# One-hots of four tokens by two VectorE operations, gates stored four tokens innermost

### Which function is being tuned?

```python
def peer_ffn(xn, w_q, sub_keys, u_tab, v_tab):
    # b, s, d -> t = b * s tokens; q: (t, 8 heads, 2, 128)
    sub_scores = jnp.einsum('thcd,hckd->thck', q, sub_keys).astype(jnp.float32)
    vals, ids = lax.top_k(sub_scores, PEER_TOPK)              # 16 of 128 keys, twice per head
    cand = vals[:, :, 0, :, None] + vals[:, :, 1, None, :]
    top_sc, pos = lax.top_k(cand.reshape(t, PEER_HEADS, PEER_TOPK * PEER_TOPK), PEER_TOPK)
    i1 = jnp.take_along_axis(ids[:, :, 0], pos // PEER_TOPK, axis=-1)
    i2 = jnp.take_along_axis(ids[:, :, 1], pos % PEER_TOPK, axis=-1)
    eid = (i1 * PEER_N_KEYS + i2).reshape(t, PEER_HEADS * PEER_TOPK)
    gate = jax.nn.softmax(top_sc, axis=-1).reshape(t, PEER_HEADS * PEER_TOPK)
    # for each token t and each of its 128 slots k:
    #   out[t] = sum_k gate[t, k] * gelu(u_tab[eid[t, k]] . x[t]) * v_tab[eid[t, k]]
```

### What was edited?

VectorE's eight operations on a group of four tokens (two per token, each with the token's slot values as a scalar per partition) become two: one `is_equal` of two tensors over 4 x 2 x 128 elements, and one product over the 4 x 128 elements of the second one-hots. The slot values come from `slotK` and `slotG`, in bf16, in which ScalarE writes each value twice side by side; VectorE reads them as pairs, repeated 64 times. Between the comparison and the product VectorE waits for its own result. ScalarE fills the new tensors with three copies per block where it had one. The gate eviction reads PSUM with four tokens innermost (a stride of 128 elements) and writes them next to each other into `gst`, where it read PSUM in order and wrote with a stride of 128 elements; the contents of `gst` are the same.

```diff
--- before.py
+++ after.py
@@ -239,7 +239,9 @@
     gst = [sb(S + 32 * KB * i, "gst%d" % i, [128, 128], BF16) for i in range(2)]
     hot = [sb(MISC + 2 * KB * i, "hot%d" % i, [4, 2, 128], BF16) for i in range(2)]
     hot.append(sb(T + 8 * KB, "hot2", [4, 2, 128], BF16))
-    slotT = [sb(MISC + 4 * KB + 1536 * i, "slotT%d" % i, [3, 128]) for i in range(2)]
+
+    slotK = [sb(MISC + 4 * KB + 1536 * i, "slotK%d" % i, [128, 2, 2], BF16) for i in range(2)]
+    slotG = [sb(MISC + 5 * KB + 1536 * i, "slotG%d" % i, [128, 2], BF16) for i in range(2)]
     pack = sb(MISC + 7 * KB, "pack", [3, 128], BF16)
     eidx = sb(MISC + 7 * KB + 768, "eidx", [2, 128], I32)
     iota = sb(MISC + 8 * KB + 768, "iota", [128], BF16)
@@ -973,7 +975,10 @@
                         if n >= 2:
                             act.wait_ge(hot_made.sem, hot_made.at((n - 2, 31)))
                         act.wait_ge(*B.filled(key))
-                        act.copy(out=slotT[n % 2], in_=psum[7][:, 0:384].rearrange("p (a b) -> p a b", a=3)
+                        for c in range(2):
+                            act.copy(out=slotK[n % 2][:, :, c, :],
+                                     in_=psum[7][:, c * 128:c * 128 + 128].unsqueeze(2).to_broadcast([128, 128, 2]))
+                        act.copy(out=slotG[n % 2], in_=psum[7][:, 256:384].unsqueeze(2).to_broadcast([128, 128, 2])
                                  ).then_inc(B.emptied(key)[0])
                     else:
                         j = key[2]
@@ -982,8 +987,8 @@
                         if j == 0 and n >= 2:
                             act.wait_ge(gate_sent[n % 2].sem, gate_sent[n % 2].at(n - 2))
                         act.wait_ge(*B.filled(key))
-                        act.copy(out=gst[n % 2][:, :, 4 * j:4 * j + 4].rearrange("p i t -> p t i"),
-                                 in_=psum[B.bank(key)][:, :].rearrange("p (t i) -> p t i", t=4)
+                        act.copy(out=gst[n % 2][:, :, 4 * j:4 * j + 4],
+                                 in_=psum[B.bank(key)][:, :].rearrange("p (t i) -> p i t", t=4)
                                  ).then_inc(B.emptied(key)[0])
 
         def second_pass():
@@ -1311,12 +1316,15 @@
                 dve.wait_ge(*B.emptied(("tr", n)))
             if k >= NHOT:
                 dve.wait_ge(*B.filled(("G", (k - NHOT) // 32, (k - NHOT) % 32)))
-            for t in range(4):
-                ab, c = hot[k % NHOT], slice(4 * j + t, 4 * j + t + 1)
-                dve.tensor_scalar(out=ab[:, t, 0, :], in0=iota, scalar1=slotT[n % 2][:, 0, c], scalar2=None,
-                                  op0=ALU.is_equal)
-                oh = dve.tensor_scalar(out=ab[:, t, 1, :], in0=iota, scalar1=slotT[n % 2][:, 1, c],
-                                       op0=ALU.is_equal, scalar2=slotT[n % 2][:, 2, c], op1=ALU.mult)
+            ab, ts = hot[k % NHOT], slice(4 * j, 4 * j + 4)
+            pairs = ab.rearrange("p t c (i d) -> p (t c) i d", d=2)
+            own(dve.tensor_tensor(out=pairs, in0=iota.rearrange("p (i d) -> p i d", d=2).unsqueeze(1)
+                                  .to_broadcast([128, 8, 64, 2]),
+                                  in1=slotK[n % 2][:, ts].rearrange("p t c d -> p (t c) d").unsqueeze(2)
+                                  .to_broadcast([128, 8, 64, 2]), op=ALU.is_equal))
+            second = ab[:, :, 1, :].rearrange("p t (i d) -> p t i d", d=2)
+            oh = dve.tensor_tensor(out=second, in0=second, in1=slotG[n % 2][:, ts].unsqueeze(2)
+                                   .to_broadcast([128, 4, 64, 2]), op=ALU.mult)
             oh.then_inc(hot_made.up((n, j)))
 
         def first_pass():
```

### What did one profiled run look like?

One profiled execution on the slowest core, in us unless ns is written; L12 is line 12 of the kernel. 1 busy time (PEld: TensorE's weight loads), 2 busy tenths in 40 slices (PEclk: granted clock), 3 DMA queues, 4 the chain that ended last, 5 costly groups with the idle time before them and its releaser, 6 DMA issues.

```text
span 3445.5 us, 45196 instructions; the slowest of 8 cores (3422.6 to 3445.5 us)
## 1 busy us (share of the span) xinstructions
PE 2994.1 (87%) x15480; PEld 1436.2 (42%) x15480; DVE 1575.5 (46%) x4183; ACT 1397.7 (41%) x1595; POOL 162.0 (5%) x257
## 2 busy tenths in 40 slices
PE   3777799998889899978888897886879999999998
PEld 2333344444445444434444343442334444444443
DVE  2545455555444312668767867842012222222224
ACT  4556555555024332577787777774100000000002
POOL 0000000000000000000000000000000000000000
PEclk9889999999899999999999999998889999999999
DMA  8554575757864834547765775679864776557734
GB/s 178 86 88 75 72 102 77 101 80 98 151 110 74 158 83 81 101 88 127 127 115 105 132 132 91 124 132 213 170 194 100 172 171 159 119 139 171 174 80 138
DMA packets 306652, 420.86 MB, mean 122 GB/s; under 512 B 156288, under 2 KB 231040, under 8 KB 289152
## 3 DMA queue, kind: packets, MB, share of 16 engines
q0 software_dynamic: 121952, 223.36, 42.1%
q1 hardware_dynamic: 184480, 194.61, 21.1%
HBM read 557.40 MB, written 83.89 MB: 186 GB/s over the span
## 4 chain that ended last, share of the span: by engine, by line
PE 60%; DVE 17%; DMA 9%; ACT 7%; issue 6%; SPq 1%; DVEq 1%; ACTq 0%; POOL 0%; POOLq 0%
PE ps L558 57%; DMA act_d<-hs 5%; DVE hot L1318 3%; DVE hot L1316 3%; DMA grow<-gate_d 2%; DMA wmq<-w_xqT 1%; PE ps L565 1%; DVE xc L1110 1%; DVE scr L1242 1%; PE ps L737 1%; SPq L1533 1%; DVE vals L1240 1%; DVE vals L1250 1%; ACT xna L803 1%; PE ps L681 1%
## 5 line engine op out<-in xcount | busy, mean ns | idle before, releaser
L558 PE MATMUL ps<-xnT,ut 128*128 128x512 bf16 x4096 | 956.4, 390 | 47.8 <-ACT hs L957 34.0
L558 PE MATMUL ps<-vt,wch 128*128 128x512 bf16 x4096 | 885.8, 379 | 22.2 <-DVE wch L1344 19.7
L985 ACT CAST gst<-ps 128x512 bf16<-128x512 f32 x256 | 617.7, 2494 | 35.5 <-PE ps L737 35.5
L558 PEld LDWEIGHTS ps<-xnT,ut 128*128 128x128 bf16 x4096 | 401.2, 100 | 512.3 <-issue 99.9
L558 PEld LDWEIGHTS ps<-vt,wch 128*128 128x128 bf16 x4096 | 400.9, 98 | 507.0 <-issue 25.0
L558 PE MATMUL ps<-xnT,w 128*128 128x512 bf16 x2048 | 457.2, 381 | 3.4 <-ACT kTm L788 1.5
L1364 DVE TENSOR_TENSOR hacc<-ps,hacc 128x512 f32<-128x512 f32 x256 | 174.5, 690 | 550.2 <-PE ps L558 550.2
L993 ACT ACTIVATE junkv<-hacc 128x2048 bf16<-128x2048 f32 x8 | 15.3, 1908 | 891.0 <-DVE hacc L1364 891.0
L1316 DVE TENSOR_SCALAR hot<-iota,slotT 128x128 bf16<-128x128 bf16 x1024 | 254.5, 248 | 167.7 <-PE ps L737 133.6
L957 ACT ACTIVATE hs<-ps 128x512 bf16<-128x512 f32 x256 | 167.6, 658 | 373.8 <-PE ps L558 243.7
L1318 DVE TENSOR_SCALAR hot<-iota,slotT 128x128 bf16<-128x128 bf16 x1024 | 314.7, 307 | 0.3
(11 more groups left out here) (191 smaller groups left out, 2321.7 us busy)
## 6 DMA issues: line engine op xcount, KB each, us to landing
ut<-peer_u POOLq DMA_DIRECT2D x128, 512.0 KB, 6.8
vt<-peer_v POOLq DMA_DIRECT2D x32, 2048.0 KB, 15.1
act_d<-hs SPq DMA_DIRECT2D x128, 256.0 KB, 6.2
gate_d<-gst SPq DMA_DIRECT2D x8, 4096.0 KB, 40.2
wch<-act_d SPq DMA_DIRECT2D x8, 4096.0 KB, 30.4
grow<-gate_d SPq DMA_DIRECT2D x32, 1024.0 KB, 12.2
w<-w_ret POOLq DMA_DIRECT2D x24, 1024.0 KB, 14.2
xs<-xw SPq DMA_DIRECT2D x16, 1024.0 KB, 6.7
```

What stands on the lines that cost most here:

```text
L558: mm = pe.matmul(dst, lhsT=lhsT, rhs=rhs, start=i == 0, stop=i == last)
L985: act.copy(out=gst[n % 2][:, :, 4 * j:4 * j + 4].rearrange("p i t -> p t i"), in_=psum[B.bank(key)][:, :].rearrange("p (t i) -> p t i", t= ...
```

### How long did it take before?

| | us |
|---|---|
| median of 3 runs | 3526.01 |
| lowest, highest of the 3 | 3441.41, 3615.85 |
| the profiled execution, its own time | 3447.03 |
| its span, slowest core (all cores 3422.6 to 3445.5) | 3445.5 |
| TensorE busy | 2994.1 (87%) |
| VectorE busy | 1575.5 (46%) |
| ScalarE busy | 1397.7 (41%) |

### Faster or slower?

New time over old: 0.9728, so faster.

The kernel after the change takes 3347.57 us in the median (3343.09 to 3396.38, 4 runs). Against the kernel before the ratio is 0.9728, 95% interval 0.970 to 0.9756: 2.7% faster. The ratio leaves out executions in which the cores of a die ran at a lower granted clock throughout, of which the medians still hold some (before: median 3483.71 us, lowest 3437.95). The forecast was 3360 us.

The account below looks back on a forecast made before the run. The prediction held the first PEER pass only partly bound by TensorE, which also waited for VectorE's one-hots and ScalarE's gate eviction. Sum: 3447 - 75 (one-hots) - 20 (eviction) + 10 (stores) = 3362, predicted 3360 us, range 3310 to 3435.

Parts of the forecast that it names:

- VectorE would be relieved by 0.5 us or more per group of four tokens: First PEER pass: eight operations occupy at most 2.2 us per group, the two new ones an estimated 1.1 us.
- the paired slot values keep the rate of a bf16 product of two tensors (0.56 ns an element): VectorE's new operations: pairs keep 0.56 ns an element; otherwise one element per cycle, 1.9 us a group, time about 3500 us.
- 70 to 80 us of the 103.6 us of waiting for one-hots would come back: First pass: gate products waited 103.6 us for VectorE's one-hots; 70 to 80 us of it was expected back.
- the forecast's 75 us for VectorE: The amount subtracted in the sum for the one-hot wait, expected to shrink by 70 to 80 us.
- the eviction would fall to about 1.0 us and be worth 20 us: ScalarE's gate eviction, 2494 ns: contiguous writes bring it near 1.0 us, saving perhaps 20 of 29.7 us of waiting.
- The three small copies of slot values, put at a few us: ScalarE, per block: three small copies replace one and cost a few us in all.
- the stores of activations stay and cost 10 us of the gain: ScalarE's 95.5 us wait for activation stores stays; a faster pass loads the queues more, taking 10 us off the gain.
- the 29.7 us that the forecast took for ScalarE's slowness: First pass: the gate products' wait for ScalarE's gate eviction, of which perhaps 20 us was expected back.

### Why was the prediction right?

**The main cause.** The first pass of the PEER layer became about 95 us shorter, because TensorE waited less for its two helpers, VectorE, which makes the one-hots, and ScalarE, which evicts the gates. Neither helper was the limit by itself. With the new one-hots alone, the kernel fell from about 3439 to 3389 us (two executions); with the new eviction alone, to 3403 us (three executions, ratio 0.9894, interval 0.9833 to 0.9956); with both, to 3346 us. From the first gate eviction to the last the traces give 984.2 us before, 932.9 with the one-hots alone, 936.3 with the eviction alone and 891.2 with both: 51.3 and 47.9 us of a joint 93.0.

**That VectorE would be relieved by 0.5 us or more per group of four tokens.** The sign was right, the size too high. The forecast took the busy sum of the eight old operations, 2.2 us, as an upper bound, and estimated 1.1 us for the new ones. The timelines show 1.55 us from the start of the first to the next instruction before and 1.14 after, a relief of 0.41 us. The new side was estimated well in sum (comparison 691 ns, product 425 ns, against estimates of 0.6 and 0.3 us plus 0.2 for starts and the wait between them), since the wait between the two is short: 0.79 us lie between their starts.

**That the paired slot values keep the rate of a bf16 product of two tensors (0.56 ns an element).** Right, and the whole VectorE half hangs on it. With the same two operations reading each slot value with an innermost step of zero, the comparison took 1224 ns and the product 692, a group held VectorE for 1.93 us, and the kernel took 3462 us, more than before (ratio 1.0067, interval 1.0044 to 1.009) and 59 us more than the old eight operations took with the same new eviction. The Trainium skill's page "VectorE: DVE Perf Modes", section "Mode 2×_1P", asks for a 16-bit type and a step of ±1 for two results per cycle. The two runs agree with it (comparison 691 ns with pairs, 1224 without), and they show that a pair, repeated by an outer step of zero, is enough.

**That 70 to 80 us of the 103.6 us of waiting for one-hots would come back.** The wait fell by 77.9 us, to 25.7, as forecast. It was not worth 77.9 us of time. With the one-hots alone it fell by 60.5 us, but the wait for evictions rose from 29.7 to 49.0 us: TensorE came sooner upon a ScalarE that was still busy (12.1 us that were not there before) and upon evictions held up behind ScalarE's waits for the stores of activations (36.9 us, 29.7 before). The kernel gained 50 us; with the new eviction already in place the new one-hots gained 57 us (3403 to 3346). Of the forecast's 75 us for VectorE a quarter to a third did not come as time.

**That the eviction would fall to about 1.0 us and be worth 20 us.** The mechanism was right, both sizes were off, on the safe side. It took 586 ns instead of 2494, and alone it was worth 36 us (15 to 57; 44 without the highest of the three executions). Its own wait fell by 20.5 us, the term that was forecast. The rest is what a count of that one wait leaves out: the key scores waited 9.2 us less for ScalarE, and the 4096 expert matmuls were busy for 13.3 us less. This last is TensorE's clock: after a stall of 10.93 us in the kernel after, 16 matmuls took 5.79 us where 3.62 is usual, and the granted clock was 0.61 in that stretch and 1.00 on either side. Before the change 19 groups of 16 expert matmuls were slow in this way, each right behind an idle stretch of TensorE, and with the new eviction alone 12. The three small copies of slot values, put at a few us, took 8.6 us of ScalarE in the whole kernel, the one copy before 6.5.

**That the stores of activations stay and cost 10 us of the gain.** Right in kind, and low in size. ScalarE's waiting for them was read as 95.5 us up to 2450 us; over the whole first pass it was 129.9 us and rose to 171.3. Although the eviction is four times as fast, the gate products waited 47.2 us for it in place of 29.7, since the eviction stands behind that DMA wait in ScalarE's program: one such wait of 16.00 us left TensorE idle for 10.93. All waits for the eviction stand so, before the change too, so the 29.7 us that the forecast took for ScalarE's slowness began as waits for stores, which the slow eviction drew out. With a gate store of 8 partitions in place of 128 (and the second pass fed with activations instead of gates) ScalarE's wait fell to 47.6 us, the gate products no longer waited for the eviction, and the kernel took 3316 us (one execution), 30 us less than after the change. That is what the large gate stores cost in all after the change; what they cost before it no run shows. The waiting for one-hots grew from 25.7 to 57.4 us there: VectorE would be the next limit, close behind.

**The sum.** 3447 - 75 - 20 + 10 = 3362 us came within 15 us of the measured 3347.57, but by errors that cancel, which is luck. As time, -50 and -36 (each part alone) stand where -75 and -20 were put, and the two parts together gave 94 us, where their single effects add up to 86 us with an uncertainty of some 20 (94 us without the highest execution of the eviction alone). TensorE's rows show the errors in two steps. The new eviction alone took 20.5 us off its own wait, as forecast, and 27.0 us off terms that the forecast put at nothing: 13.3 us of slow restarts, 9.2 of the key scores' wait, 4.5 of idle time before the expert matmuls. The new one-hots on top of it took 78.5 us off the wait for one-hots (104.2 to 25.7), close to the 75 of the forecast, but the wait for evictions that the stores hold up rose by 38.0 us (9.2 to 47.2), where 10 were put. So 27 us were missed on one side and 28 on the other.

### What carries over to other kernels?

The wait that a profile names for one of two helpers isn't the worth of its repair (here 60.5 us less waiting gave 50 us, and 20.5 us less gave 36), so try each part alone and compare the time between two fixed events of the stage. A bf16 value that an operation of two tensors repeats along its innermost dimension is worth writing twice and reading as a pair: here reading it with a step of zero took 1224 ns in place of 691 for 1024 elements and undid the gain. A wait put down to a fast instruction can be a DMA's that stands ahead of it in the same engine's program: all 47.2 us of waiting for the eviction of 586 ns did.

### What did the runs show of the hardware?

The gate eviction reads PSUM with a stride of 128 fp32 elements, and that cost nothing to be seen: 586 ns for 512 elements, as against 599 ns for the gelu that reads its bank in order. The same elements written to SBUF with a stride of 256 bytes took 2494 ns, 4.9 ns each. The Trainium skill's page "SBUF — State Buffer", section "Door 1: The DMA port swizzle", states that SBUF accesses which cross to a new 16-byte line each time pay a penalty. The trace agrees for ScalarE's writes: with every element 256 bytes from the last it took 2494 ns, and with four of them in 8 neighbouring bytes 586. The runs have no other run length, so where the penalty ends stays open.

ScalarE's other instructions became shorter without being changed: the gelu's mean fell from 658 to 599 ns, also with the new eviction alone. In the timelines an instruction that follows right behind the slow eviction is shown with 0.94 us and overlaps it, and one that starts after an idle stretch with 0.60; so I read the difference as the place where the profile puts the start of a queued instruction; no run here tests that.
